# Norm to projection in a two-block network: gain and bias applied in the PSUM banks, slabs split at other places, last slabs in another order

## What was changed

The chunk's gain and bias are applied by VectorE in its PSUM bank (semaphore `scaled`), ScalarE copies the bank to x_hi, and VectorE subtracts that from the bank for x_lo: before, ScalarE read the bank with gain and bias, and VectorE took two steps through vbuf. The slab that was split beside the norm's small steps is split ahead of them; the two behind them are split after chunks 1 and 4 instead of ahead of chunk 0 (at layer 0 all three stay ahead). The loads of a layer's parameters come behind the chunks instead of ahead of them. In every `rows_t`, tile 2 and tile 3 of the first of the last three slabs are run earlier, so that its slot is released 30 matmuls ahead of the end instead of 12. The number of matmuls is the same.

```diff
@@ -96,7 +96,7 @@
     "probs_t", "probs_t_copied",
     "values", "values_read",
     "last_half", "half_summed", "summed", "variance", "shift_ready",
-    "deviation", "normalised", "last_normalised", "gain_used",
+    "deviation", "normalised", "last_normalised", "gain_used", "scaled",
     "relu", "relu_used",
     "narrow_products", "narrow_copied",
     "taps0", "convolved", "activated",
@@ -741,11 +741,12 @@
                     both(t, single, a)
                     both(t, single + 1, b)
                 c = take()
-                for t in (0, 1):
-                    both(t, single + 2, c)
-                for k, slot in ((single, a), (single + 1, b), (single + 2, c)):
+                both(2, single, a)
+                both(0, single + 2, c)
+                both(3, single, a).then_inc(slab_used, 1)
+                both(1, single + 2, c)
+                for k, slot in ((single + 1, b), (single + 2, c)):
                     both(2, k, slot)
-                both(3, single, a).then_inc(slab_used, 1)
                 for half in range(2):
                     part(3, single + 1, b, half)
                     part(3, single + 2, c, half)
@@ -1510,14 +1511,15 @@
                 load((gain[:, 0, :], A[g][l].partition_broadcast(P)), (gain[:, 1, :], A[b][l].partition_broadcast(P)),
                      (gain_f[:, 0, :], per_feature(g, l)), (gain_f[:, 1, :], per_feature(b, l)))
 
-            def normalise_tiles(beside=None, last=False):
-
+            def normalise_tiles(first=None, beside=None, last=False):
 
                 def normalise(t):
                     act.wait_ge(s["shift_ready"], done.at("shift_ready", t + 1))
                     act.activation(res[:, t, :], res[:, t, :], ACT.Identity, scale=rdev[:, t:t + 1],
                                    bias=shift[:, t:t + 1]).then_inc(out_normalised if last else s["normalised"], 1)
 
+                if first is not None:
+                    first()
                 for t in range(NT):
                     if t == NT - 1:
                         normalise(t - 1)
@@ -1529,8 +1531,14 @@
                         beside()
                 done.passed(**NORM)
 
-            def norm_high_parts():
-                high_parts(x_hi, affine=lambda k: (gain_f[:, 0, k:k + 1], gain_f[:, 1, k:k + 1]))
+            def norm_high_parts(splits):
+
+                for k in range(KD):
+                    act.wait_ge(s["scaled"], done.at("scaled", k + 1))
+                    act.activation(x_hi[:, k, :], ps[:, k, :], ACT.Copy).then_inc(s["hi_ready"], 1)
+                    if splits and k in (1, 4):
+                        split(1)
+                done.passed(transposed=KD, scaled=KD)
 
 
             act.dma_start(const[:, 0:P], A["tables"][:, 0:P]).then_inc(first_landed, 16)
@@ -1726,14 +1734,15 @@
 
             for l in range(LAYERS):
                 end = L_BASE + (l + 1) * N_LAYER
-                split(RING if l == 0 else RING - 1)
+                if l == 0:
+                    split(RING)
+                norm_high_parts(splits=l > 0)
                 load((taps[:, :, :], per_feature("conv_w_2", l)),
                      (tap_bias[:, :], per_feature("conv_b_2", l)),
                      (gate_bias[:, 0, :], per_feature("b_rg_2", l)),
                      (gate_bias[:, 1, :], per_feature("b_ig_2", l)),
                      (lam[:, 0, :], per_feature("lru_lambda_2", l)),
                      (sink[:, :], A["sinks_2"][l].partition_broadcast(P)))
-                norm_high_parts()
 
                 def landed(n):
                     act.wait_ge(s["params_landed"], done.at("params_landed", 16 * n))
@@ -1883,11 +1892,10 @@
                 act.wait_ge(s["gain_used"], done.at("gain_used", 1))
                 load_norm("ln1_g_2", "ln1_b_2", l)
                 split(KD - TAIL)
-                normalise_tiles(beside=lambda: split(1))
+                normalise_tiles(first=lambda: split(1))
                 done.passed(products=NT)
                 landed(6 + 4)
-                split(TAIL - 1)
-                norm_high_parts()
+                norm_high_parts(splits=True)
                 for i in range(4):
                     act.wait_ge(kv_stored[i], 4 * KV_UNITS)
                 load((kc[:, :, :].rearrange("p (u c) n -> p u (c n)", c=2), kvs[l, 0:4].rearrange("u p n -> p u n")),
@@ -1935,7 +1942,7 @@
                 landed(6 + 4 + 3 + 4 + 4)
                 split(FF_HALVES[1][1] - TAIL)
                 assert slab.n == end
-                normalise_tiles(beside=(lambda: split(1)) if l < LAYERS - 1 else None, last=l == LAYERS - 1)
+                normalise_tiles(first=(lambda: split(1)) if l < LAYERS - 1 else None, last=l == LAYERS - 1)
                 done.passed(products=2 * NT, evacuated=18 + 8 + 8, gain_used=3, gates_full=2 * pairs, hidden=2 * pairs,
                             params_landed=16 * (6 + 4 + 3 + 4 + 4))
 
@@ -1978,15 +1985,22 @@
                                              ALU.subtract).then_inc(s["lo_ready"], 1)
                 done.passed(hi_ready=KD)
 
-            def low_of_normed():
-
+            def low_of_normed(landed):
+
+                def low(k):
+                    dve.wait_ge(s["hi_ready"], done.at("hi_ready", k + 1))
+                    dve.tensor_tensor(x_lo[:, k, :], ps[:, k, :], x_hi[:, k, :].bitcast(F32), ALU.subtract)\
+                       .then_inc(s["lo_ready"], 1)
+
+                dve.wait_ge(s["params_landed"], done.at("params_landed", 16 * landed))
                 for k in range(KD):
-                    dve.wait_ge(s["hi_ready"], done.at("hi_ready", k + 1))
-                    link(dve.scalar_tensor_tensor(vbuf[:, k % 2, :], ps[:, k, :], gain_f[:, 0, k:k + 1],
-                                                  x_hi[:, k, :].bitcast(F32), ALU.mult, ALU.subtract))
-                    dve.tensor_scalar(x_lo[:, k, :], vbuf[:, k % 2, :], gain_f[:, 1, k:k + 1], None, ALU.add)\
-                       .then_inc(s["lo_ready"], 1)
-                done.passed(hi_ready=KD)
+                    dve.wait_ge(s["transposed"], done.at("transposed", k + 1))
+                    dve.tensor_scalar(ps[:, k, :], ps[:, k, :], gain_f[:, 0, k:k + 1], gain_f[:, 1, k:k + 1], ALU.mult,
+                                      ALU.add).then_inc(s["scaled"], 1)
+                    if k >= 1:
+                        low(k - 1)
+                low(KD - 1)
+                done.passed(hi_ready=KD, transposed=KD)
 
             def from_banks(nt=T):
                 return lambda k: ps[:, k, 0:nt]
@@ -2426,7 +2440,7 @@
 
 
             for l in range(LAYERS):
-                low_of_normed()
+                low_of_normed(0)
 
                 dve.wait_ge(s["params_landed"], done.at("params_landed", 16 * 6))
                 link(dve.tensor_scalar(lam[:, 0, :], lam[:, 0, :], -1.0, None, ALU.mult))
@@ -2567,15 +2581,16 @@
                 done.passed(taps0=8, i_done=8, i_used=8, tanh_done=8, decay_done=8, mult2=8, mult=8, gelu_done=8,
                             chunk_ready=8, evacuated=18 + 8 + 8, branch_read=8, hi_ready=8, products=8)
                 layer_norm(ALPHA2)
-                low_of_normed()
+                low_of_normed(6 + 4)
                 residual_gain()
                 attention(UNITS3, width3, sc3, lambda unit: None, 256 ** -0.5,
                           lambda unit: heads(ot3[:, unit[0], 512 * unit[1]:512 * unit[1] + 512], 2))
                 n = len(UNITS3)
                 done.passed(scores=n, scores_read=n, probs=2 * n, probs_t=n, values=n, products=8)
                 low_parts(oh3, ol3, from_banks())
+                done.passed(transposed=KD)
                 layer_norm(ALPHA2)
-                low_of_normed()
+                low_of_normed(6 + 4 + 3 + 4)
                 residual_gain()
                 pairs = 0
                 for half, (c0, n) in enumerate(FF_HALVES):
```

## What the kernel has to compute

```python
def layer_norm_2(x, g, b):
    xf = x.astype(jnp.float32)
    mu = jnp.mean(xf, axis=-1, keepdims=True)
    var = jnp.mean(jnp.square(xf - mu), axis=-1, keepdims=True)
    y = (xf - mu) * lax.rsqrt(var + LN_EPS)
    return (y * g.astype(jnp.float32) + b.astype(jnp.float32)).astype(x.dtype)
...
# a layer of the second block; ALPHA2 = DEEPNORM_ALPHA
u = layer_norm_2(ALPHA2 * u + hybrid_mixer(u, ...), ln1_g, ln1_b)        # rnn and windowed attention
u = layer_norm_2(ALPHA2 * u + cross_attention(u, mem, ...), ln2_g, ln2_b)
u = layer_norm_2(ALPHA2 * u + swiglu(u, ffn_wi, ffn_wo), ln3_g, ln3_b)
```

## The kernel as it stood

| | |
|---|---|
| median of 3 runs | 2731.35 us |
| the profiled execution | 2729.13 us, span 2727.3 us |
| TensorE busy (PE) | 2595.5 us, 95% |
| VectorE, ScalarE, GpSimd busy | 1299.9, 1090.7, 837.0 us |
| the chain that ended last | PE 87%, DVE 8%, ACT 2%, issue 1%, DMA 1% |
| granted clock | 0.978 of full speed on the whole |

### Profiler output for the unedited kernel

The page is one execution under the profiler, slowest core; times in us unless marked ns, Lnnn a source line. Parts: engine busy times, 40 slices in busy tenths (PEclk is TensorE's granted clock), DMA queues, the critical chain, the costliest instruction groups (busy, mean ns, idle before and its releaser), DMA issues.

```text
span 2727.3 us, 30622 instructions
## 1 busy us (share of the span) xinstructions
PE 2595.5 (95%) x12190; PEld 2075.9 (76%) x12190; DVE 1299.9 (48%) x1841; ACT 1090.7 (40%) x1696; POOL 837.0 (31%) x354
## 2 busy tenths in 40 slices
PE   7998999999899999989999999999999999999997
PEld 6777787777676788878788888766888878788886
DVE  2895456777548646544431010576457353610113
ACT  2344235566426547333322122347374233322232
POOL 3300010000131344432234444321444432344344
PEclk9998989999999999999999999999999999999999
DMA  6242238899621233341223323221333331233332
GB/s 205 86 108 60 74 135 287 312 354 343 200 74 47 62 93 101 95 130 62 78 77 109 108 92 102 71 62 33 100 93 101 109 108 55 70 100 116 93 93 77
DMA packets 220078, 318.80 MB, mean 117 GB/s; under 512 B 17185, under 2 KB 176033, under 8 KB 219809
## 3 DMA queue, kind: packets, MB, share of 16 engines
q1 hardware_dynamic: 201184, 284.24, 32.7%
q10 hardware_dynamic: 16592, 24.72, 2.7%
q0 software_dynamic: 2160, 7.89, 0.8%
HBM read 301.06 MB, written 15.75 MB: 116 GB/s over the span
## 4 chain that ended last, share of the span: by engine, by line
PE 87%; DVE 8%; ACT 2%; issue 1%; DMA 1%; ACTq 0%; POOL 0%; DVEq 0%; SPq 0%
PE ps L639 80%; PE ps L790 4%; PE ps L651 3%; DVE stats L2061 1%; DVE rows L2071 1%; DVE pair_l L2356 1%; DMA rows<-in_x 1%; DVE x_lo L1987 1%; DVE xc L2217 0%; DVE shift L2090 0%; DMA xblk<-xs 0%; ACT pair_h L1665 0%; ACT w_hi L1438 0%; DVE rows L2083 0%; DVE qf L2447 0%
## 5 line engine op out<-in xcount | busy, mean ns | idle before, releaser
L603 POOL TENSOR_TENSOR w_lo<-w_raw,w_hi 128x1024 fp32r<-128x1024 f32 x331 | 814.8, 2472 | 1512.2 <-ACT w_hi L1438 1512.1
L639 PE MATMUL ps<-x_hi,w_hi 128*128 128x512 f32 x1624 | 656.4, 404 | 19.0 <-DVE x_lo L1987 16.5
L639 PE MATMUL ps<-x_lo,w_hi 128*128 128x512 f32 x1624 | 640.0, 394 | 0.0
L639 PE MATMUL ps<-x_hi,w_lo 128*128 128x512 f32 x1624 | 637.7, 393 | 0.0
L1438 ACT ACTIVATE w_hi<-w_raw 128x1024 fp32r<-128x1024 f32 x331 | 340.5, 1052 | 459.3 <-PE ps L639 447.8
L639 PEld LDWEIGHTS ps<-x_hi,w_hi 128*128 128x128 f32 x1624 | 308.1, 190 | 103.7 <-issue 19.4
L639 PEld LDWEIGHTS ps<-x_lo,w_hi 128*128 128x128 f32 x1624 | 307.7, 189 | 71.0
L639 PEld LDWEIGHTS ps<-x_hi,w_lo 128*128 128x128 f32 x1624 | 308.3, 190 | 67.1 <-issue 2.9
L2591 DVE TENSOR_TENSOR fhd<-fsg,ps 128x512 f32<-128x512 f32 x44 | 30.2, 687 | 391.6 <-PE ps L639 391.5
L2356 DVE TENSOR_TENSOR pair_l<-pair_raw,pair_h 128x2048 fp32r<-128x2048 f32 x84 | 189.8, 2288 | 47.4 <-ACT pair_h L1665 47.2
L1665 ACT ACTIVATE pair_h<-pair_raw 128x2048 fp32r<-128x2048 f32 x84 | 157.7, 1908 | 4.3 <-ACT yb L1680 2.8
(11 more groups left out here) (402 smaller groups left out, 4297.0 us busy)
## 6 DMA issues: line engine op xcount, KB each, us to landing
w_raw<-in_w_in SPq DMA_DIRECT2D x102, 512.0 KB, 3.7
w_raw<-in_ffn_wi SPq DMA_DIRECT2D x88, 512.0 KB, 3.6
pair_raw<-in_w_gate SPq DMA_DIRECT2D x56, 512.0 KB, 5.8
pair_raw<-in_w_up SPq DMA_DIRECT2D x56, 512.0 KB, 7.1
pair_raw<-in_w_down SPq DMA_DIRECT2D x56, 512.0 KB, 6.4
w_raw<-in_ffn_wo SPq DMA_DIRECT2D x44, 512.0 KB, 3.6
w_raw<-in_w_out SPq DMA_DIRECT2D x24, 512.0 KB, 3.6
kv_raw<-in_ckv_w SPq DMA_DIRECT2D x20, 512.0 KB, 4.5
```

The source lines that it names most:

```text
L603: pool.tensor_tensor(w_lo[:, slot, :], w_raw[:, slot, :], w_hi[:, slot, :].bitcast(F32), ALU.subtract).then_inc(lo_done, 1)
L639: ins = pe.matmul(o, a, b, start=first, stop=last)
```

## Measured

The kernel needs nearly the same time, 0.47% less.

The kernel after takes 2717.58 us, the median of 5 runs (2714.38 to 2719.04), beside 2729.89 us for 5 runs of the kernel before. The ratio is 0.9953 with a 95% interval of 0.9941 to 0.9966. By the medians 12.3 us are gone, by the ratio 12.8. The forecast was 2726, in a range from 2719 to 2732.

The account below looks back on a forecast made before the run. TensorE, busy 95% of the span, was taken as the bound, with only its gaps at norms in reach. Earlier starts 12, early slab 1, two longer norms minus 2.6, late loads minus 5: 5.4 us off, 2726 us, range 2719 to 2732.

Parts of the forecast that it names:

- the mechanism of the earlier starts: Between a norm and the next projection: new VectorE steps reading PSUM are not stretched by GpSimd's slabs; 12 us together.
- The split over the norms: Product starts earlier by about 2.8 us at the first norm, 2.3 at two with a fast clock, 1.6 at three.
- The slow transposes: At three norms the transposes ahead of the product themselves end later, so its start gains only 1.6 us.
- the way to a slower kernel: Softplus and late slabs stall TensorE 8 us a layer, restarting at low clock: about 2738 us; slower by over 0.2%: 0.10.
- the late parameter loads: Loads behind the eight copies put softplus behind the first projection's end: stalls of 3.5 us in layer 1, 1.5 in layer 0.
- The order of the last slabs and the early split: At the norms: shift step's 1.71 us goes, first row tile 1.36 later; 1 us gained, 2.6 lost at two other norms.

## Afterwards

### Why the prediction was right and where it was wrong

**The main cause.** The kernel became about 12.8 us faster, 2717.58 us beside 2729.89, because VectorE now makes the low part of each chunk in steps that GpSimd's work on weight slabs doesn't hold up. TensorE therefore restarts 2 us earlier behind each of six norms, and it runs fewer of the matmuls that follow at the low clock. With this form alone, nothing else of the change made, the kernel took 2709.96 us, ratio 0.9927 to the one before. With all of the change but this form it took 2728.99 us, ratio 1.0005. So the form carries more than the whole gain, and the rest of the change gives some of it back.

**Right: the mechanism of the earlier starts, and their sum.** The forecast said that the new steps, with PSUM among their inputs, would not be stretched, and that the starts would come 12 us earlier in sum. In the six norms the time from the last normalise to the first matmul went from 35.4 to 23.4 us. The split over the norms (2.8 us at the first, 2.3 at two, 1.6 at three) was not right: each gained 1.94 to 2.05 us. So the sum of 12 came out in part by luck, as errors both ways cancelled. The slow transposes, which were to cap the gain at 1.6, were themselves shorter at two of the three norms (2.63 instead of 3.22 us for the 14 of them ahead of layer 1's mixer), and at the third the product began 0.28 us ahead of their modelled end.

**Wrong: the step that failed is the sum, which had no term for the clock.** It took the gain at a restart to be the earlier start and nothing more, put the whole change at 5.4 us, and named low clock only in the way to a slower kernel. But in the kernel before, the matmuls behind the gap ran at 1.2 GHz, 0.43 us apart instead of 0.23, for about 3 to 6 us at each norm. In the six stretches from a projection's first matmul to the next norm, 72 matmuls came that far apart before, 37 in the kernel after and 22 with the new form alone. At 0.2 us each that is 7.0 us less in the full change, about what the forecast was short of the measured 12.8. With the new form alone these stretches took 11.3 us less, 10 of them by this count, beside 12.0 for the earlier starts. The mean granted clock in the 27 us around the restarts rose from 0.85 to 0.93. The profile before held this term: behind the wait at 2204.04 us, 14 slow matmuls followed.

**Right in its mechanism, too small in its size: the late parameter loads.** The forecast saw that loads issued behind the eight copies push softplus behind the first projection and starve the fourth slab, and put that at 5 us. Moving the loads alone, in the kernel with the new form, cost 9.7 us in the trace and took the ratio from 0.9927 to 0.9961. The waits for the low parts of slabs grew by 6.8 us; in the full change the two stalls were 2.9 us in layer 0 (forecast 1.5) and 3.9 in layer 1 (forecast 3.5). The rest is the clock again: with the loads moved, 36 matmuls were slow instead of 22, and behind the 3.9 us stall the start of the 24th matmul came 7.7 us after that of the first, where 23 steps of 0.228 us make 5.2.

**The order of the last slabs and the early split: forecast as 1.6 us lost, measured as a small gain at most.** The norms themselves did what the forecast said. The small shift step shrank from 1.71 to 0.16 us, the first row tile came 1.36 us later, and the last normalise of the five norms followed the product's last matmul 0.2 us sooner, 1 us in all. The first block's norm took 1.36 us longer and the last norm 1.3. What was left out is that a slot released 18 matmuls earlier also removes two waits for a slab, 2.1 us in sum, in the feed-forward parts. With this part alone the kernel took 2726.36 us, ratio 0.9991 (0.9981 to 1.0000), and its trace had 56 slow matmuls instead of 72, another 3.2 us, though the gaps at the restarts were as long as before. With the new form, this part and the slabs split after chunks 1 and 4, and the loads ahead, the ratio was 0.9929, beside 0.9927 for the new form alone: no difference that these runs can tell.

**Why these steps are held up and the others aren't.** In the kernel before, two GpSimd subtractions over SBUF operands run from 1214.00 to 1218.67 us. The old VectorE step that adds a per-partition scalar to an SBUF buffer starts at 1216.36 and lasts 2.60 us instead of 0.49; the step that reads a PSUM bank and one SBUF operand starts in the same stretch at 1215.57 and lasts 0.75, as always. The shift step of 128x1 elements, which reads two SBUF operands, lasts until GpSimd ends too (to 1209.40, beside 1209.38). The Trainium skill, "SBUF — State Buffer", section "Who interferes with whom", says that VectorE and GpSimd share a pair of ports and that on VectorE's side this concerns instructions in a 2-port mode, where the one that issues later blocks fully, or with two SBUF inputs beside a GpSimd instruction that reads SBUF, while one with at most one SBUF input outside the 2-port modes doesn't contend. The traces agree for the shift step, with two SBUF inputs, and for the new steps, with one at most: none of the 48 new x_lo steps lasted longer than 0.692 us in the kernel after, beside 2.60 for the longest before, and with the new form alone, where GpSimd worked on two slabs right across the restart, none lasted longer than 0.693 us. The old step has one SBUF input beside its scalar, so by that section it would have to have run in a 2-port mode; no run here shows the mode itself.

**What stays open.** Of the 11.3 us of the second part, the slow matmuls account for 10; the spacings of over 0.5 us add up alike in both traces, and the other 1.3 us are not explained. Nor is it shown how much of the 10 us is owed to the shorter gaps. The count of slow matmuls fell to 56 with the order of the slabs alone, which left the gaps as they were, and there is one trace for each kernel. The time of the new form alone is about 20 us below the one before, which leaves 8 us and not 11.3 beside the 12.0. It was also not measured why what lies ahead of the first of the six norms took 742 to 749 us in the traces; the kernels with the new form alone and with the loads ahead were among the later ones there and yet the fastest in all.

### What to carry to other kernels

Where a step of VectorE on the critical path runs beside GpSimd, try the form that reads a PSUM bank and at most one operand in SBUF. Here steps of 0.81 and 0.69 us that weren't held up were worth more than 0.75 and 0.49 that were. The gaps of TensorE were paid twice in the kernel before, once as the wait and once as the slow matmuls behind it, so a forecast for shortening such a gap should add up the rows at the low clock that follow it. And before a small load is moved behind the critical steps, look at who waits for it next: here ScalarE, whose next job was the slab that TensorE needed.

### What the runs showed of the hardware

- VectorE's step of 128x1 elements with two SBUF operands took 0.16 us alone and 1.71 us beside GpSimd's subtraction; the reciprocal and the add of an immediate on 128x1 elements in the same stretch stayed at 0.15 us.
- VectorE scaled 128x512 float32 within PSUM in place, with gain and bias per partition, in 0.81 us, and the pair with the subtraction came every 1.32 us; the old pair came every 1.18 us. TensorE waited 0.28 us for the second chunk and then no more, where six fast matmuls per chunk take 1.36 us.
- The granted clock did not come out the same at each restart of the same form: with the PSUM form alone the six 27 us stretches had 1.00, 0.94, 0.94, 0.87, 0.94 and 0.87. The traces show no work that sets the 0.87 ones apart. The kernel before varied in the same way: in one set of 19 executions, 4 took 2721.7 to 2723.5 us at a mean granted clock of 0.980 or 0.981, and the other 15 took 2725.9 to 2732.8 us at 0.976 to 0.979.
